# The two products of each RWKV level as 64x64 quadrants of TensorE's array

## The chip, the core and the metric

The kernel runs on one core of a Trainium2 chip, as one launch. The metric is device time in microseconds of an execution; the time of the kernel before is the median of three executions, 812.24 us (811.12 to 812.48). The profile shows one further execution, taken by the hardware profiler.

## The reference

One layer of a streaming encoder over 512 tokens of 1024 features, in fp32:

```
z      = RMSNorm(h) @ w_in                      # columns for RWKV and for attention
y_rwkv = rwkv7(token_shift(z[:, :1792]))        # 8 heads of 64
y_att  = chunk_band_attention(z[:, 1792:])      # 8 heads of 64
h     += concat(y_rwkv, y_att) @ w_out
h     += moe(RMSNorm(h))                        # 32 experts in 4 groups, 2 per token
h     += sigmoid(RMSNorm(h) @ Wg + bg) * (p @ Wp)
out    = RMSNorm(h)
```

The change is in the RWKV part. Its recurrence per head and token is

```
sa    = state @ a_t
state = state * w_t + sa b_t^T + v_t k_t^T      # state is 64x64
y_t   = state @ r_t
```

## The kernel before

The recurrence is computed in chunks of 64 tokens (C = 64, eight chunks). Within a chunk the dependence of each token on the earlier ones is a triangular 64x64 system, whose inverse is needed. Two chunks share one 128x128 matrix as its two diagonal blocks; the off-diagonal blocks are zero. A head pair `p` (four of them, `NP`) has eight such matrices, four tiles of 128 tokens times two heads, in `t_inv` (the inverse so far), `t_inv_t` (its transpose) and `chunk_scores` (the triangular matrices).

The inverse is built by doubling in levels `l` of 1 to 5 (`LV`). A level makes blocks of twice the size right. For each half `s` of the eight matrices (four at a time) it does, in this order: TensorE transposes the inverse so far (L1680, at levels 2 to 5) and multiplies the triangular matrix by it (L1687, the first product, into PSUM bank `s`). ScalarE copies the transposes out (L969) and then the product (L971, into `m_t`). TensorE multiplies the transposed inverse by that (L1657, or L1659 with swapped operands at the last level; the second product, into bank 2 + `s`, function `update`). VectorE copies the result into the inverse where the level's mask is set (L1261).

Each engine runs one instruction list in order. In the lists the halves alternate: first product of half 0, of half 1, second product of half 0, a slot, second product of half 1, a slot. In a slot stands work of other head pairs: step `k` of the sequential state update of pair `p - 1` (TensorE L1497 and L1501, VectorE L1121, later the group norm) and of the preparation of pair `p + 1` (decays, norms, low-rank products). Before the levels of a pair TensorE computes its scores (L1634) and token-row transposes (L1642), after them the products with the finished inverse (L1699) and the chunk matrices (L1704 to L1728). Semaphores pass between the engines: `x_mm` and `x_ready` for the first product and its copy, `tr_mm` and `tt_ready` for the transposes, `d_mm` and `t_ready` for the second product and the masked copy. Each is raised by the last instruction of its four.

Around the stage: the combined projection (L1554) and attention run before it; after it the output projection (L1737), the routing, the sixteen expert passes, whose weights are loaded in a ring of eleven units, and the gated per-layer embedding. The ring's first loads are issued by the sync engine on events at the end of the RWKV stage (`q_mm`, `yr_ready`) and behind it.

The code of the levels, and what calls it:

## Time and profile before

| what | value |
|---|---|
| median of three executions | 812.24 us |
| the profiled execution | 811.52 us |
| its span | 809.6 us |
| mean granted TensorE clock | 0.973 |
| TensorE busy | 723.6 us, 89% of the span |
| VectorE busy | 324.1 us, 40% |
| ScalarE busy | 284.8 us, 35% |
| GpSimd busy | 111.4 us, 14% |

The span is the part of the execution from the first to the last instruction in the trace. A busy time is the time in which at least one instruction of the engine runs; matmuls overlap, so a busy TensorE need not be at its peak. The chain that ended last is followed back from the last instruction, at each step to what released it, or to the instruction before it on its engine; its pieces, in order of time, add up to the span. A line such as L1687 is the line of the kernel's code. An fp32 matmul shows as two matmul records and two weight loads.

### The profile page before, as it was taken

How to read it: one execution, taken by the hardware profiler on the slowest of the kernel's cores; microseconds unless marked ns; L12 is line 12 of the kernel's file. 1: busy time of each engine (PE TensorE's matmuls, PEld its weight loads, DVE VectorE, ACT ScalarE, POOL GpSimd, SP SyncE). 2: the span in 40 equal slices, each digit the busy share in tenths (PEclk: the TensorE clock that was granted, in tenths of full speed). 3: DMA queues.
4: the chain of work that ended last, by engine and by line, in shares of the span. 5: the costliest groups of instructions: out<-in, count | busy, mean ns of one | idle time of the engine just before them, and what ended most of it. 6: DMA issues, size and time to landing. Idle time of an engine off the chain costs nothing.

```text
span 809.6 us, 11573 instructions
## 1 busy us (share of the span) xinstructions
PE 723.6 (89%) x4754; PEld 535.4 (66%) x4754; DVE 324.1 (40%) x645; ACT 284.8 (35%) x508; POOL 111.4 (14%) x132
## 2 busy tenths in 40 slices
PE   3999999999889999998999987999999977786993
PEld 3877777976678787887877874555555543443882
DVE  4323342556456566566331461212112111116465
ACT  7322333246483664843422210101111011026274
POOL 0000010034140102116520001111111111000000
PEclk9999999999999999999999997999999999998997
DMA  9233241110002200000073598999999999997002
GB/s 320 75 104 104 68 135 58 53 53 28 1 1 108 102 1 2 1 9 1 2 285 131 197 405 365 409 420 419 420 419 420 419 421 420 413 404 296 2 26 78
DMA packets 42117, 153.71 MB, mean 190 GB/s; under 512 B 5968, under 2 KB 20048, under 8 KB 29008
## 3 DMA queue, kind: packets, MB, share of 16 engines
q1 hardware_dynamic: 37456, 144.49, 45.2%
q0 software_dynamic: 4608, 8.46, 2.8%
q8 instruction: 39, 0.64, 0.3%
q14 instruction: 14, 0.11, 0.0%
HBM read 148.77 MB, written 12.62 MB: 199 GB/s over the span
## 4 chain that ended last, share of the span: by engine, by line
PE 62%; DMA 12%; DVE 9%; ACT 9%; issue 5%; SPq 3%; DVEq 0%; POOL 0%; POOLq 0%; ACTq 0%
PE psum L1554 11%; PE psum L1831 10%; DMA arena<-w_in 8%; PE psum L1737 5%; PE psum L1847 5%; PE psum L1687 3%; PE psum L1550 3%; PE psum L1773 3%; PE psum L1915 2%; SPq L613 2%; PE psum L1634 2%; PE psum L1657 2%; ACT parts L894 2%; ACT L833 2%; DVE arena L1261 1%
## 5 line engine op out<-in xcount | busy, mean ns | idle before, releaser
L1831 PE MATMUL psum<-arena 128*64 128x256 f32 x1024 | 118.8, 390 | 15.8 <-DMA arena<-w_in 15.0
L1554 PE MATMUL psum<-parts 128*128 128x512 f32 x528 | 126.3, 398 | 3.5 <-DVE parts L1188 2.2
L1554 PEld LDWEIGHTS psum<-parts 128*128 128x128 f32 x528 | 99.7, 190 | 29.0 <-issue 8.4
L1831 PEld LDWEIGHTS psum<-arena 128*64 128x64 f32 x1024 | 76.0, 141 | 62.8 <-issue 17.3
L1847 PE MATMUL psum<-arena 128*64 128x512 f32 x256 | 60.2, 613 | 8.1 <-ACT arena L1029 8.1
L1025 ACT ACTIVATE arena<-psum,arena 128x256 f32<-128x256 f32 x16 | 7.6, 474 | 161.7 <-PE psum L1831 161.7
L1387 DVE SCALAR_TENSOR_TENSOR arena<-psum,arena 128x256 f32<-128x256 f32 x16 | 7.7, 484 | 129.6 <-ACT arena L1025 129.6
L1183 DVE TENSOR_TENSOR parts<-arena,parts 128x2048 fp32r<-128x2048 f32 x13 | 29.8, 2292 | 61.1 <-ACT parts L894 61.1
L1261 DVE COPY_PREDICATED arena<-arena,psum 128x512 f32<-128x512 uint32 x40 | 29.4, 736 | 48.9 <-PE psum L1657 40.1
L1915 PE MATMUL psum<-parts 128*128 128x512 f32 x192 | 47.1, 406 | 1.4 <-DVE parts L1444 1.4
L833 ACT ACT_TABLE_LOAD x37 | 47.5, 1283 | 1.4 <-PEq L1988 0.7
L1737 PE MATMUL psum<-parts 128*128 128x512 f32 x192 | 46.6, 398 | 1.2 <-ACT arena L986 1.2
L1687 PE MATMUL psum<-arena 128*128 128x128 f32 x320 | 43.0, 277 | 1.2 <-PE psum L1642 1.2
L1915 PEld LDWEIGHTS psum<-parts 128*128 128x128 f32 x192 | 37.2, 196 | 10.1 <-DVE parts L1444 1.8
L1847 PEld LDWEIGHTS psum<-arena 128*64 128x64 f32 x256 | 17.7, 139 | 39.5 <-issue 28.4
L1737 PEld LDWEIGHTS psum<-parts 128*128 128x128 f32 x192 | 35.5, 188 | 9.5 <-ACT arena L986 1.4
L1687 PEld LDWEIGHTS psum<-arena 128*128 128x128 f32 x320 | 39.1, 192 | 3.6 <-issue 3.5
L1773 PE MATMUL psum<-arena 128*128 128x128 f32 x192 | 28.2, 293 | 8.6 <-DVE arena L1452 5.1
L1657 PEld LDWEIGHTS psum<-arena 128*128 128x128 f32 x256 | 31.6, 192 | 6.2 <-issue 3.8
L1773 PEld LDWEIGHTS psum<-arena 128*128 128x128 f32 x192 | 24.4, 195 | 16.4 <-issue 11.7
L1392 DVE COPY arena<-psum 128x512 f32<-128x512 f32 x16 | 11.1, 691 | 60.0 <-PE psum L1847 60.0
L1657 PE MATMUL psum<-arena 128*128 128x128 f32 x256 | 34.1, 277 | 1.0 <-ACT arena L971 1.0
(252 smaller groups left out, 1080.2 us busy)
## 6 DMA issues: line engine op xcount, KB each, us to landing
arena<-w_in SPq DMA_DIRECT2D x64, 1024.0 KB, 23.8
arena<-w2e_in SPq DMA_DIRECT2D x32, 1024.0 KB, 24.0
arena<-w_in_in SPq DMA_DIRECT2D x13, 1024.0 KB, 5.6
arena<-w_out_in SPq DMA_DIRECT2D x2, 2048.0 KB, 11.1
arena<-gate_w_in SPq DMA_DIRECT2D x4, 1024.0 KB, 21.1
arena<-y_rows SPq DMA_DIRECT2D x8, 512.0 KB, 8.8
arena<-x_in SPq DMA_DIRECT2D x4, 512.0 KB, 4.9
arena<-bias_in SPq DMA_DIRECT2D x8, 256.0 KB, 2.9
```

Of the source, the lines that this page charges most:

```text
L833: act.preload_act_table_set(functions)
L1183: dve.tensor_tensor(slab_lo[:, n % 2], slabs[:, n % RING], slab_hi[:, n % 2].bitcast(F32), ALU.subtract).then_inc(slab_lo_ready, 1)
L1261: dve.copy_predicated(dst, level_mask(l).unsqueeze(1).to_broadcast([P, 4, P]), bank(2 + s).rearrange("p (m t) -> p m t", t=P)).then_inc(t_ ...
L1550: ins = pe.matmul(zb[:, 0:SLAB], h[:, k, what[1] * P:(what[1] + 1) * P], w[:, n % 2, k, :], start=first, stop=last)
L1554: ins = pe.matmul(zb, w[:, n % 2, k, c:c + P], h[:, k, :], start=first, stop=last)
L1657: ins = pe.matmul(bank(2 + s)[:, n * P:(n + 1) * P], t_inv_t[:, i, :], m_t[:, i, :], start=True, stop=True)
L1687: ins = pe.matmul(bank(s)[:, n * P:(n + 1) * P], score(2 * s + n // 2, n % 2, B_SIDE, A_ROW), t_inv[:, 4 * s + n, :], start=True, stop=True)
L1737: ins = pe.matmul(bank(o), y, w, start=(start and x == 0), stop=(stop and x == 2))
L1773: ins = pe.transpose(bank(b0 + g)[:, (k % 4) * P:(k % 4 + 1) * P], rows[:, k:k + (P - 1) * KD + 1:KD], ident)
L1831: ins = pe.matmul(bank(2 + s)[64 * e:64 * e + 64, m * DE:(m + 1) * DE], x_slot_t[:, k, 64 * e:64 * e + 64], unit(i, m)[:, e, k, :], start= ...
L1847: ins = pe.matmul(bank(5 + n)[64 * e:64 * e + 64, :], hid_t[:, k, 64 * e:64 * e + 64], unit(i, 2)[:, e, k, n * 512:(n + 1) * 512], start=( ...
L1915: ins = pe.matmul(bank(4 + 2 * (t % 2) + n), rows[:, t, k, :], w, start=(k == 0 and x == 0), stop=(k == KD - 1 and x == 2))
```

## The change

The two products work on the two diagonal 64x64 blocks of each matrix in place of the whole 128x128 matrix. Each matmul becomes two, one with partitions 0 to 63 and columns 0 to 63 of its operands, one with partitions and columns 64 to 127. The result of block `a` of half `s` goes to PSUM bank `b + (s ^ a)`, partitions of block `a`, so the two blocks of one half lie in different banks and the banks 0 to 3 are used as before. The order alternates: for each of the four matrices block `s` first, then block `1 - s`. The copies behind them, ScalarE's L971 and VectorE's L1261, are split in two: one instruction per block, each on 64 partitions with 4 x 64 elements, the semaphore raised by the second. Transposes, the copies of transposes, the products with the finished inverse and all else stay.

```diff
--- before.py
+++ after.py
@@ -527,6 +527,16 @@
             return lambda s: m[:, 4 * s:4 * s + 4, :]
 
         B_SIDE, K_SIDE, A_ROW, R_ROW = 0, 1, 0, 1
+
+        CHUNK_ROWS = (slice(0, C), slice(C, 2 * C))
+
+        def block_of(b, s, a, n, count=1):
+
+            return bank(b + (s ^ a))[CHUNK_ROWS[a], n * C:(n + count) * C]
+
+        def blocks_of(b, s, a):
+
+            return block_of(b, s, a, 0, 4).rearrange("p (m t) -> p m t", t=C)
 
         SPLIT_ORDER = ("y4", "y5", "y6", "y7", "y0", "y1", "w4", "w5", "w6", "w7", "w0", "w1", "w2", "y2", "w3")
 
@@ -968,7 +978,9 @@
                             act.wait_ge(tr_mm, 2 * m + s + 1)
                             act.activation(mats(t_inv_t)(s), bank(4 + s).rearrange("p (m t) -> p m t", t=P), ACT.Copy).then_inc(tt_ready, 1)
                         act.wait_ge(x_mm, 2 * m + s + 1)
-                        act.activation(mats(m_t)(s), bank(s).rearrange("p (m t) -> p m t", t=P), ACT.Copy).then_inc(x_ready, 1)
+                        for a in range(2):
+                            ins = act.activation(m_t[CHUNK_ROWS[a], 4 * s:4 * s + 4, CHUNK_ROWS[a]], blocks_of(0, s, a), ACT.Copy)
+                        ins.then_inc(x_ready, 1)
                     for s in range(2):
                         slot(2 * (l - 1) + s, p - 1 if p else None, p + 1 if p + 1 < NP else None)
                 for s in range(2):
@@ -1258,7 +1270,10 @@
                     for s in range(2):
                         dve.wait_ge(d_mm, 2 * m + s + 1)
                         dst = mats(t_inv if l < LV else t_inv_t)(s)
-                        dve.copy_predicated(dst, level_mask(l).unsqueeze(1).to_broadcast([P, 4, P]), bank(2 + s).rearrange("p (m t) -> p m t", t=P)).then_inc(t_ready, 1)
+                        for a in range(2):
+                            where = level_mask(l)[CHUNK_ROWS[a], CHUNK_ROWS[a]].unsqueeze(1).to_broadcast([C, 4, C])
+                            ins = dve.copy_predicated(dst[CHUNK_ROWS[a], :, CHUNK_ROWS[a]], where, blocks_of(2, s, a))
+                        ins.then_inc(t_ready, 1)
                         slot(2 * (l - 1) + s, p - 1 if p else None, p + 1 if p + 1 < NP else None)
                 dve.wait_ge(rp_mm, p + 1)
                 dve.tensor_tensor(tiled(r_eff), tiled(bank(2)), ar_dec[p][:, :, R_ROW, :], ALU.add).then_inc(rp_ready, 1)
@@ -1653,10 +1668,9 @@
                         pe.wait_ge(tt_ready, 2 * m + s + 1)
                     for n in range(4):
                         i = 4 * s + n
-                        if l < LV:
-                            ins = pe.matmul(bank(2 + s)[:, n * P:(n + 1) * P], t_inv_t[:, i, :], m_t[:, i, :], start=True, stop=True)
-                        else:
-                            ins = pe.matmul(bank(2 + s)[:, n * P:(n + 1) * P], m_t[:, i, :], t_inv_t[:, i, :], start=True, stop=True)
+                        for a in (s, 1 - s):
+                            left, right = (x[CHUNK_ROWS[a], i, CHUNK_ROWS[a]] for x in ((t_inv_t, m_t) if l < LV else (m_t, t_inv_t)))
+                            ins = pe.matmul(block_of(2, s, a, n), left, right, start=True, stop=True)
                     ins.then_inc(d_mm, 1)
 
                 for l in range(1, LV + 1):
@@ -1684,7 +1698,9 @@
                         else:
                             pe.wait_ge(tt_ready, 2 * LV * p + s + 1)
                         for n in range(4):
-                            ins = pe.matmul(bank(s)[:, n * P:(n + 1) * P], score(2 * s + n // 2, n % 2, B_SIDE, A_ROW), t_inv[:, 4 * s + n, :], start=True, stop=True)
+                            for a in (s, 1 - s):
+                                ins = pe.matmul(block_of(0, s, a, n), score(2 * s + n // 2, n % 2, B_SIDE, A_ROW)[CHUNK_ROWS[a], CHUNK_ROWS[a]],
+                                                t_inv[CHUNK_ROWS[a], 4 * s + n, CHUNK_ROWS[a]], start=True, stop=True)
                         ins.then_inc(x_mm, 1)
                     for s in range(2):
                         if (l, s) != (1, 0):
```

## Rows read from the trace of the kernel before

**Rows 1.** The page, parts 1 and 4: busy time; shares of the chain.

```profile
PE 723.6 (89%) x4754; PEld 535.4 (66%) x4754; DVE 324.1 (40%) x645; ACT 284.8 (35%) x508; POOL 111.4 (14%) x132
...
PE 62%; DMA 12%; DVE 9%; ACT 9%; issue 5%; SPq 3%; DVEq 0%; POOL 0%; POOLq 0%; ACTq 0%
```

**Rows 2.** Busy time by engine in one stretch, with instructions, clock, DMA.

```profile
core 0: us, PE busy (x) PEld busy (x) DVE busy (x) ACT busy (x) POOL busy (x), PEclk, DMA share, GB/s
218.00:413.00 195.00, 180.58 (x1572) 155.34 (x1572) 113.12 (x213) 112.46 (x207) 50.50 (x42) 1.00 0.08 27
```

**Rows 3.** Groups by line, TensorE, 205 to 415 us: busy, mean, idle before.

```profile
L1687 PE MATMUL psum<-arena 128*128 128x128 f32 x320 | 43.0, 277 | 1.2 <-PE psum L1642 1.2
L1657 PE MATMUL psum<-arena 128*128 128x128 f32 x256 | 34.1, 277 | 1.0 <-ACT arena L971 1.0
...
L1659 PE MATMUL psum<-arena 128*128 128x128 f32 x64 | 8.6, 281 | 0.8 <-ACT arena L971 0.8
```

**Rows 4.** Chain (start, us, what): first and last group, pairs 0 to 3.

```profile
218.08 1.13 PE psum L1687 x8
...
248.57 0.91 PE psum L1659 x8
...
267.09 1.13 PE psum L1687 x8
...
302.18 0.89 PE psum L1659 x8
...
319.20 1.13 PE psum L1687 x8
...
354.28 0.89 PE psum L1659 x8
...
371.30 1.13 PE psum L1687 x8
...
393.17 0.91 PE psum L1657 x8
```

**Rows 5.** The chain, pair 2: transposes, then half-array products behind the levels.

```profile
328.20 0.44 PE psum L1680 x4
...
357.21 1.02 PE psum L1704 x16
...
359.37 0.87 PE psum L1714 x16
360.24 1.09 PE psum L1718 x16
361.33 0.22 PE psum L1725 x4
...
363.98 0.59 PE psum L1642 x4
```

**Rows 6.** Groups by line, VectorE, 205 to 415 us.

```profile
L1261 DVE COPY_PREDICATED arena<-arena,psum 128x512 f32<-128x512 uint32 x40 | 29.4, 736 | 48.9 <-PE psum L1657 40.1 <-PE psum L1659 8.4
...
L1269 DVE SCALAR_TENSOR_TENSOR arena<-arena,psum 128x128 f32<-128x128 f32 x32 | 8.6, 342 | 5.0 <-PE psum L1718 5.0
```

**Rows 7.** Groups by line, ScalarE, 205 to 415 us.

```profile
L971 ACT ACTIVATE arena<-psum 128x512 f32<-128x512 f32 x40 | 23.8, 595 | 12.2 <-PE psum L1687 12.1
...
L977 ACT ACTIVATE arena<-psum 128x256 f32<-128x256 f32 x16 | 4.9, 380 | 3.4 <-PE psum L1699 3.4
```

**Rows 8.** Waits of TensorE, whole span: total us, times, longest.

```profile
PE psum L1657 <- ACT arena L971: 1.0, 2, 0.8
```

**Rows 9.** The chain: a copy in pair 3, and expert weights.

```profile
376.28 2.25 DVE arena L1119
...
679.44 32.38 DMA arena<-w_in
```

**Rows 10.** One line's instructions: duration ns min/median/max, first and last start.

```profile
L1672 PE MATMUL psum<-arena x64: 222/275/276, 219.0 to 373.9; 128*128 128x64 f32 x64
```

## The prediction

> **What bounds the kernel now.** I read the page first: TensorE is busy 723.6 us of the span, and the chain that ended last is 62% TensorE [rows 1]. The changed code runs only in the RWKV stage, so the next view is the busy time in that stretch, 218 to 413 us [rows 2]: TensorE 180.58 us of 195.00 at a granted clock of 1.00, the upper of its two levels (2.4 GHz), VectorE 113.12, ScalarE 112.46. The reader is to see that TensorE is nearly full there and the two others have room. The groups by line then size what the change touches [rows 3]: 320 matmul records of the first product and 256 + 64 of the second, 43.0 + 34.1 + 8.6 = 85.7 us of TensorE's time. Each fp32 matmul leaves two records, so these are 160 matmuls of each product, four to a group, 40 groups of each.
>
> Busy time isn't yet path. The chain in order of time tells which groups set the end. I counted in it the pieces of these two products: 10 in head pair 0, 13 each in pairs 1 and 2, 11 in pair 3, so 47 of the 80 groups [rows 4]. (In pair 2 a fourteenth, near 338 us, ends together with the VectorE work beside it, which pair 1's chain takes in its place; I leave it out.) Between them the chain goes through transposes, ScalarE's copies and table loads, and VectorE's predicated copies.
>
> **The change part by part.** *Removed and added on TensorE.* A group of four 128x128 products with 128 moving columns takes 0.89 us [rows 4]: eight records of 0.111 us. It becomes eight 64x64 products with 64 moving columns, sixteen records. No row shows a 64x64 tile. The nearest are half-array products with 128 moving columns: sixteen records that alternate between the two column halves take 0.87 us, and four that alternate between the two row halves 0.22 us [rows 5]. One record per 0.055 us is half the 0.111 us of a full one, so two halves run beside each other nearly perfectly, in either direction. The new products differ in moving 64 columns, and in lying on the diagonal, apart in rows and in columns. If pairs overlap and time goes with columns, a group is half of 0.87, 0.44 us; if no record comes faster than every 0.055 us, it is 0.87. I take 0.44, since both half-array forms overlap. The gain is 0.45 us a group, 47 x 0.45 = 21.2 us.
>
> *Added on TensorE: changes of tile shape.* The transposes between the products, and the other products in the slots, stay 128x128, so each level now changes shape three times into quadrants and three times out. The trace shows such changes elsewhere [rows 5]. The first sixteen records of column halves after a 128x128 group take 1.02 us, later ones 0.87: 0.15 more. The first sixteen of row halves take 1.09 against 4 x 0.22 = 0.88: 0.20. Four transposes after another shape take 0.59, after the same shape 0.44: 0.15. So I count 0.15 into quadrants (64 weight columns), 0.15 into transposes, 0.20 into 128-column products, and nothing where TensorE waits for another engine ahead of the change. On the chain that leaves for pair 0 five changes into quadrants, one into transposes, two into full products (1.30 us); for pairs 1 and 2 seven, two and two each, and 0.05 before the products with the finished inverse, where the rest falls into a gap that is there now (1.80 us each); for pair 3 seven, three and one (1.70 us). Sum 6.6 us for 41 changes. Bounds: 0.07 each, half of the smallest seen, as half the rows and columns are in use, to 0.20: 2.9 to 8.2 us.
>
> *Copies split in two.* VectorE's predicated copy of 512 elements takes 736 ns [rows 6]. Two of 256, on 64 partitions each, replace it. A 128-element operation that reads PSUM takes 342 ns, so an element costs (736 - 342) / 384 = 1.03 ns and a start 211 ns; back to back these take 8.6 / 32 = 0.27 us each, so 0.07 overlaps. Two halves then cost 2 x (0.211 + 0.263) - 0.07 = 0.88, 0.14 us more (0.21 without overlap, 0.07 if a second start overlaps too). The chain crosses 19 such copies: 2.7 us, bounds 1.3 to 4.0. On ScalarE one copy of 512 takes 595 ns; two of 256 back to back are busy 4.9 / 8 = 0.61 us [rows 7]. I take 0.05 more (0.02 to 0.10) at 9 crossings: 0.45 us, bounds 0.2 to 0.9. No copy waits on anything new: the semaphore is raised by the second half as before by the whole. Behind the longer copies stand, on VectorE, the state additions of the previous pair and the preparation of the next, on ScalarE the other evacuations; TensorE waits for these, and those that count are in the 28 crossings.
>
> *What hides, and what is late next.* The other 33 groups lie beside ScalarE's table loads or VectorE's preparation and gain nothing. In pair 3 the chain through a level stays TensorE, VectorE's copy, its two additions, TensorE; the second half's product, now shorter, drops further off it. ScalarE's evacuation of the first product is covered by the other half's transposes and product before its reader comes: 0.44 + 0.89 us now, 0.59 + 0.59 = 1.18 then, against 0.65 for the two copies and 0.28 for the end of the last record (277 ns [rows 3]). So 0.25 us stay to spare; in the whole kernel the second product waited only 1.0 us for this copy [rows 8]. In pair 3 a small copy of VectorE takes 2.25 us in the chain [rows 9]; the shift in time may give or cost 0.5 us there.
>
> *Downstream.* The stage ends at 413 us; the longest DMA piece of the chain, expert weights, is 32.38 us near 680 us [rows 9]. The first of these loads are issued on events of this stage and the next, so they move with it, and I take the gain as arriving whole.
>
> Sum: -21.2 + 6.6 + 2.7 + 0.45 = -11.4 us. The profiled execution took 811.52 us (span 809.6), 0.7 under the median of 812.24; it becomes 800.1, and the median 800.8. With overlap as assumed the bounds are: best -21.2 - 1.0 (a 64-column record ends 0.05 us sooner, 222 against 275 ns [rows 10], at 19 crossings) + 2.9 + 1.3 + 0.2 = -17.8; worst -21.2 + 8.2 + 4.0 + 0.9 = -8.1. Own range 794.5 to 804.
>
> **The rivals.** *A, slower: records come no faster.* Place: each of the 47 groups. If a record costs 0.055 us whatever its columns, because issue or the array limits it, or because diagonal quadrants don't overlap, a group keeps 0.87 us and gains 0.02; the 9.75 us of shape changes and copies remain: -0.9 + 9.75 = +8.9, 821.1 us. It decides from a gain under 9.75 / 47 = 0.21 us on, a group of 0.68 us, 0.043 us a record. For it: no stream of records that I read is faster than 0.055 us. Against: both streams at that rate are explained by 128 columns in two halves. The Trainium skill has a rule of this kind (TensorE: Matmul & The Clock Gate, section Step-by-step: what each phase is for): with hardware decode off, the sequencer's microcode spends about 62 ns on each MATMUL. By that, an estimate, a group would be 16 x 0.062 = 0.99 us and the sum 47 x 0.10 + 9.75 = +14.5. The trace speaks against the rule as a bound here, since its sixteen records in 0.87 us [rows 5] are faster than 62 ns each.
>
> *B: changes into and out of quadrants cost more.* At 0.30 us in place of 0.16 the 41 changes cost 5.7 us more: -5.7, 806.5 us. For it: no row shows a change into a quadrant. Against: column halves and row halves cost nearly alike.
>
> *C: the time doesn't move.* The gain goes to waits that become late: were each of the 40 second products held up 0.3 us by ScalarE's split copies, that would be 12 us, 812.8 us. Against: the 0.25 us to spare above, and the waits of now.
>
> **How the numbers follow.** Forecast 0.66, A 0.13, B 0.14, C 0.07. A measurement of this kernel tells a change from none at about 0.2%, 1.6 us. Forecast and B are faster; C is half within 0.2% and half faster: faster 0.83, same 0.04, slower 0.13. The range takes the forecast's own 794.5 to 804 and goes up past B to 808; A stays outside.
>
> **What would show it.** Right: a group of sixteen records in about 0.45 us, the records of a diagonal pair some nanoseconds apart; transposes behind it at 0.59; two half copies 0.88 us together; the RWKV stage 11 us shorter, later stages as long as before; granted clock 1.00 in the stage. Wrong: groups at 0.87 (A), gaps of 0.3 us at each change (B), idle of TensorE that ends with ScalarE's half copies (C). A granted clock that falls in the stage, with a less filled array, would be none of these.

## The result, and the profile after

The changed kernel takes 807.0 us in the median of four executions (806.42 to 809.11), the kernel before, measured beside it, 811.99 (811.12 to 812.48): a ratio of 0.9943, with a 95% interval of 0.9928 to 0.9959. It is faster by 5.0 us. The forecast was 800.8, a gain of 11.4, and less than half of that came. 807.0 lies in the upper part of the stated range, 804 to 808, which had been added for rival B. (Timed again in the last experiment, ten executions: 808.95 against 812.24, 0.9959, 0.9934 to 0.9983.)

The page of the kernel after, busy time and shares of the chain, against [rows 1]:

```profile
PE 707.4 (88%) x5394; PEld 505.6 (63%) x5394; DVE 331.5 (41%) x685; ACT 292.2 (36%) x548; POOL 111.4 (14%) x132
...
PE 58%; ACT 15%; DMA 8%; DVE 8%; issue 5%; SPq 5%; DVEq 0%; POOL 0%; POOLq 0%; ACTq 0%
```

TensorE is busy 16.2 us less; ScalarE's share of the chain rose from 9% to 15%. The groups by line in the stage, after (219 to 411 us), against [rows 3, 6, 7]; the columns are busy us, mean ns of one, idle time ahead with what ended it:

```profile
L1275 DVE COPY_PREDICATED arena<-arena,psum 64x256 f32<-64x256 uint32 x80 | 35.4, 442 | 36.9 <-PE psum L1673 35.8
L982 ACT ACTIVATE arena<-psum 64x256 f32<-64x256 f32 x80 | 30.0, 375 | 4.8 <-PE psum L1702 4.2
L1702 PE MATMUL psum<-arena 64*64 64x64 f32 x640 | 27.3, 224 | 1.7 <-PE psum L1657 1.2
L1673 PE MATMUL psum<-arena 64*64 64x64 f32 x640 | 26.8, 223 | 7.0 <-ACT arena L982 6.8
```

The two products fell from 85.7 to 54.1 us of TensorE. The copies behind them rose: ScalarE's from 23.8 to 30.0 us (0.75 us for a group's two against 0.595), VectorE's from 29.4 to 35.4 (0.885 against 0.735). TensorE's waits for ScalarE's copy ahead of the second product rose from 1.8 us [rows 3] to 6.8.

How a level runs where the change works, from the chain of waits after, pair 3 (start us, us, what):

```profile
379.28 0.61 PE psum L1702 x16
379.89 0.59 PE psum L1694 x4
380.48 0.61 PE psum L1702 x16
381.09 0.50 PE psum L1673 x15
381.58 0.02 issue
381.61 0.44 DVE arena L1275
382.05 0.01 issue
382.06 0.45 DVE arena L1275
```

The reader is to see a first product with the change of shape in it at 0.61 us, transposes behind quadrants at 0.59, a second product behind a first at 0.50 (15 of its records), and VectorE's two halves end to end. Each is within 0.06 us of the price that the forecast gave it. Pairs 1 and 2 look different. The chain after, pair 1:

```profile
276.72 0.69 ACT arena L869
277.41 0.49 ACT arena L979
277.89 0.26 ACT arena L982
278.15 0.01 issue
278.17 0.38 ACT arena L982
278.55 0.02 issue
278.57 0.60 ACT arena L979
...
279.92 1.28 ACT L843
...
290.91 0.39 ACT arena L982
...
291.34 0.68 PE psum L1673 x15
```

From 276.7 to 291.3 us the path is ScalarE alone: copies of transposes (L979), the two half copies (L982), table loads (L843) and, in the lines left out, the exponentials of the next pair. In the whole of pair 1 the chain holds 25.9 us of ScalarE, against 3.9 before; in pair 2 the same.

The table gives the length of each pair (from its first product to the next pair's; the last to the end of ScalarE's copies of the chunk matrices, L986 in the kernel before), worked out from the starts in each trace, with the runs told of below. A star marks a pair in which the granted clock was under 1.00 (0.93 to 0.97); such a pair is not read. The last column is how long VectorE's two small copies of pair 3 took, L1119 in the kernel before, of which more below.

| kernel | us of an execution | pair 0 | 1 | 2 | 3 | stage | copies |
|---|---|---|---|---|---|---|---|
| before | 811.5 | 49.01 | 52.11 | 52.10 | 42.08 | 195.3 | 3.38 |
| after | 809.1 | 48.75 | 52.04 | 52.05 | 38.90 | 191.7 | 0.39 |
| after_again | 811.8 | 49.63* | 52.03 | 52.02 | 38.88 | 192.6 | 0.39 |
| after_timed | 810.2 | 48.74 | 52.04 | 52.03 | 40.14 | 193.0 | 2.59 |
| one_copy | 802.3 | 48.99* | 50.91* | 50.05 | 37.46 | 187.4 | 0.39 |
| after_one_act | 803.9 | 47.42 | 50.05 | 50.03 | 37.47 | 185.0 | 0.39 |
| act_halves | 813.7 | 49.65 | 53.09 | 53.05 | 42.67 | 198.5 | 3.35 |
| act_columns | 812.5 | 49.18 | 52.28 | 52.29 | 43.83* | 197.6 | 3.37 |
| one_each | 794.1 | 44.98 | 48.76 | 48.78 | 36.50 | 179.0 | 0.67 |
| after_one_dve | 804.8 | 45.36 | 51.07 | 51.06 | 37.65 | 185.1 | 0.95 |
| both_one | 793.9 | 43.50 | 48.22 | 48.23 | 35.85 | 175.8 | 0.95 |
| dve_halves | 814.1 | 50.42 | 53.88 | 53.89 | 43.02 | 201.2 | 3.07 |
| wide_both | 798.7 | 45.63 | 49.82 | 49.82 | 37.15 | 182.4 | 0.68 |
| first_only | 809.7 | 49.23* | 51.95 | 51.97 | 40.11 | 193.3 | 0.38 |
| second_only | 814.8 | 49.52 | 53.93* | 52.74 | 43.83* | 200.0 | 3.35 |
| before_shift | 809.7 | 49.02 | 52.11 | 52.12 | 40.62 | 193.9 | 0.98 |
| after_shift | 807.4 | 48.74* | 52.03 | 52.03 | 39.97 | 192.8 | 2.42 |

From before to after the stage lost 3.6 us: 0.3 in pair 0, 0.1 in pairs 1 and 2 together, 3.2 in pair 3 (1.9 in after_timed). What follows it took as long as before, 396.2 and 396.1 us. The profiled execution shows only 2.4 of the 5.0 us, as it was the longest of its four, 2.1 above their median. One place of that can be seen, ahead of the stage; busy time by engine after; the last three numbers are the granted clock, the DMA share and GB/s:

```profile
200.00:219.47 19.47, 15.87 (x120) 11.64 (x117) 7.65 (x16) 6.88 (x21) 4.12 (x6) 0.82 0.00 1
```

Here the clock was 0.82 on the mean, between the two levels, and the stage began 1.4 us later than before, 219.47 against 218.08.

### The profile page after: what moved, and what is told of

The parts are those of the page before. It is cut to its first block, busy times and chain, and to the rows that moved or that the text cites. A ratio compares the mean times of both kernels' runs of the same rounds, so it can differ in the third digit from the quotient of the medians.

```text
span 807.3 us, 12933 instructions
## 1 busy us (share of the span) xinstructions
PE 707.4 (88%) x5394; PEld 505.6 (63%) x5394; DVE 331.5 (41%) x685; ACT 292.2 (36%) x548; POOL 111.4 (14%) x132
## 4 chain that ended last, share of the span: by engine, by line
PE 58%; ACT 15%; DMA 8%; DVE 8%; issue 5%; SPq 5%; DVEq 0%; POOL 0%; POOLq 0%; ACTq 0%
PE psum L1569 11%; PE psum L1847 11%; PE psum L1753 5%; PE psum L1863 5%; SPq L623 4%; DMA arena<-w_in 4%; ACT L843 3%; PE psum L1565 3%; PE psum L1789 3%; PE psum L1931 2%; PE psum L1649 2%; ACT arena L982 2%; ACT parts L904 2%; PE psum L1603 1%; PE psum L1702 1%
## 5 line engine op out<-in xcount | busy, mean ns | idle before, releaser
L1847 PE MATMUL psum<-arena 128*64 128x256 f32 x1024 | 121.1, 395 | 13.0 <-DMA arena<-w_in 12.0
L1569 PEld LDWEIGHTS psum<-parts 128*128 128x128 f32 x528 | 98.6, 188 | 29.4 <-issue 9.2
L1863 PE MATMUL psum<-arena 128*64 128x512 f32 x256 | 58.5, 598 | 8.0 <-ACT arena L1041 8.0
L1275 DVE COPY_PREDICATED arena<-arena,psum 64x256 f32<-64x256 uint32 x80 | 35.4, 442 | 36.9 <-PE psum L1673 35.8
L1789 PE MATMUL psum<-arena 128*128 128x128 f32 x192 | 27.9, 290 | 10.4 <-DVE arena L1467 7.5
L1789 PEld LDWEIGHTS psum<-arena 128*128 128x128 f32 x192 | 24.2, 195 | 18.3 <-issue 14.0
L1673 PEld LDWEIGHTS psum<-arena 64*64 64x64 f32 x640 | 21.9, 134 | 18.9 <-ACT arena L982 15.7
L804 POOL DMA_INDIRECT arena<-token_rows,arena x16 | 16.4, 1027 | 121.2 <-DVE arena L1402 108.8
L1673 PE MATMUL psum<-arena 64*64 64x64 f32 x640 | 26.8, 223 | 7.0 <-ACT arena L982 6.8
L982 ACT ACTIVATE arena<-psum 64x256 f32<-64x256 f32 x80 | 30.0, 375 | 4.8 <-PE psum L1702 4.2
```

The costliest lines, as they stand in the source:

```text
L982: ins = act.activation(m_t[CHUNK_ROWS[a], 4 * s:4 * s + 4, CHUNK_ROWS[a]], blocks_of(0, s, a), ACT.Copy)
L1275: ins = dve.copy_predicated(dst[CHUNK_ROWS[a], :, CHUNK_ROWS[a]], where, blocks_of(2, s, a))
L1569: ins = pe.matmul(zb, w[:, n % 2, k, c:c + P], h[:, k, :], start=first, stop=last)
L1673: ins = pe.matmul(block_of(2, s, a, n), left, right, start=True, stop=True)
L1789: ins = pe.transpose(bank(b0 + g)[:, (k % 4) * P:(k % 4 + 1) * P], rows[:, k:k + (P - 1) * KD + 1:KD], ident)
L1847: ins = pe.matmul(bank(2 + s)[64 * e:64 * e + 64, m * DE:(m + 1) * DE], x_slot_t[:, k, 64 * e:64 * e + 64], unit(i, m)[:, e, k, :], start= ...
```

## The experiments

Three theories. S: ScalarE's two half copies cost more than a whole one and hold the levels. V: VectorE's two do. N: ScalarE's own stream (evacuations, exponentials, table loads) was level with TensorE already, so pairs 1 and 2 could not gain much whatever the copies cost. The first runs asked about ScalarE.

**one_copy.** The first product's blocks go to the two banks of a half in an order in which one instruction can take them all. Both products of half `s` now write banks `2 * s` and `2 * s + 1`. The diff is cut to the copy:

```diff
-for a in range(2):
-    ins = act.activation(m_t[CHUNK_ROWS[a], 4 * s:4 * s + 4, CHUNK_ROWS[a]], blocks_of(0, s, a), ACT.Copy)
-ins.then_inc(x_ready, 1)
+act.activation(m_blocks[:, s], psum[:, 2 * s:2 * s + 2, 0:2 * C].rearrange("p x (j t) -> p x j t", t=C), ACT.Copy).then_inc(x_ready, 1)
```

> The changed kernel with the blocks of the first product placed so that one ScalarE copy on all 128 partitions, 256 elements each, takes them (two PSUM banks per half, m_t packed); the second product and VectorE's two copies stay. Theory S (ScalarE's two half copies, 0.76 us end to end, made ScalarE the bound of pairs 0 to 2): the copy takes 0.39 us, pairs 1 and 2 fall from 52.0 us to 48 to 50, pair 0 from 48.8 to 47 or 48, pair 3 stays near 37.5; the whole 800 to 804 us. Rival V (VectorE's two copies, 0.9 us, hold the levels): pairs 0 to 2 stay within 0.5 us of the changed kernel, 806 to 807 us. Rival N (the ends of pairs 1 and 2 hang on ScalarE's chain of norm and table loads, level with TensorE already in the kernel before): at most 1 us per pair, 804 to 806 us.

Measured: 802.5 us in the median of four against 812.5 for the kernel before beside it, a ratio of 0.987 (0.9825 to 0.9915). Its copy of 128x256 takes 0.38 us for a group, half of the two. Pair 2 fell by 2.0 us, pair 3 by 1.4.

**after_one_act.** The changed kernel with one of ScalarE's two copies; that of the lower blocks is left out, and `m_t` is cleared once ahead of the stage (not in the cut):

```diff
-for a in range(2):
+for a in range(1):
     ins = act.activation(m_t[CHUNK_ROWS[a], 4 * s:4 * s + 4, CHUNK_ROWS[a]], blocks_of(0, s, a), ACT.Copy)
```

> The changed kernel with the second of ScalarE's two half copies left out (the lower block of the first product isn't copied, m_t is cleared once instead), so 0.38 us less ScalarE work per half and level. Theory S: as one_copy, pairs 1 and 2 at 48 to 50 us, TensorE's waits for the copy nearly gone. Rival V: pairs 0 to 2 as in the changed kernel (48.8, 52.0, 52.0). Rival N: 51 us or more for pairs 1 and 2.

Measured: pairs 1 and 2 at 50.05, the same as pair 2 of one_copy. S holds: 0.38 us less of ScalarE per group and 2.0 us less per pair, while TensorE's and VectorE's work stayed. This run keeps the PSUM banks of the changed kernel and one_copy doesn't, so the equal pairs also say that the other banks cost nothing. But both stop at 50.05, with VectorE's half copies now 6.7 us of the chain in each of these pairs, which left V open.

**act_halves and act_columns.** The kernel before, 128x128 products, with ScalarE's copy in two: by partition halves, as the change has it, or by column halves on all 128 partitions. In act_halves the off-diagonal blocks of `m_t` are cleared once; the diffs are cut to the copies.

```diff
# act_halves
+for a in range(2):
+    ins = act.activation(m_t[CHUNK_ROWS[a], 4 * s:4 * s + 4, CHUNK_ROWS[a]], bank(s)[CHUNK_ROWS[a], :].rearrange("p (m t) -> p m t", t=P)[:, :, CHUNK_ROWS[a]], ACT.Copy)
# act_columns
+for half in range(2):
+    ins = act.activation(m_t[:, 4 * s + 2 * half:4 * s + 2 * half + 2, :], bank(s)[:, half * 2 * P:(half + 1) * 2 * P].rearrange("p (m t) -> p m t", t=P), ACT.Copy)
```

> The kernel before, whole 128x128 products, with ScalarE's copy of the first product alone split in two, one per diagonal block on 64 partitions (one PSUM bank for both; m_t is cleared once). Theory S: the two run end to end, 0.76 us against 0.60, since the same engine's copies on 128 partitions overlap and those on different partition halves don't; pairs 1 and 2 grow by 0.5 to 1.5 us each, the kernel by 1 to 3 us. If the two PSUM banks of the changed kernel are what keeps them apart, they overlap here: 0.64 us together.

> The kernel before with ScalarE's copy of the first product split by matrices, two copies of 128 partitions and 256 elements. Theory S: they overlap, 0.26 to 0.28 us from start to start and 0.64 us together, as line 977 does; pairs grow by 0.1 to 0.4 us. If two copies never overlap behind a matmul, 0.76 us as in the changed kernel.

Measured, the group by line of act_halves and then that of act_columns:

```profile
L983 ACT ACTIVATE arena<-psum 64x256 f32<-64x256 f32 x80 | 30.0, 375 | 10.9 <-PE psum L1700 10.4
```

```profile
L972 ACT ACTIVATE arena<-psum 128x256 f32<-128x256 f32 x80 | 26.3, 383 | 12.7 <-PE psum L1689 12.7
```

One instruction is about as long in both (375 and 383 ns), and half the partitions save nothing. But two of them are busy 0.75 us on different partition halves and 0.66 on the same partitions: on the same partitions the second starts 0.1 us before the first ends, on different halves it doesn't. The bank isn't the reason, as both kernels read one bank per group. Nor is it the width of the copy or its runs of 64 columns, as the kernel after shows:

```profile
277.31 0.59 ACT L979 ACTIVATE arena<-psum 128x512 f32<-128x512 f32 x1
277.78 0.76 ACT L982 ACTIVATE arena<-psum 64x256 f32<-64x256 f32 x2
...
278.57 0.60 ACT L979 ACTIVATE arena<-psum 128x512 f32<-128x512 f32 x1
```

The first half copy, on partitions 0 to 63, starts 0.1 us before the copy of transposes ahead of it ends. The copy of transposes behind the second half, on partitions 64 to 127, starts 0.03 us after that has ended. So the overlap goes where the first partition changes, and a split takes it from the next copy too. In the pairs at full clock the split by columns costs 0.2 us each, that by partitions 0.6 to 1.0, 3.2 us in the stage, where the forecast had 0.45.

**one_each.** one_copy, and VectorE's copy in one instruction too (the diff, against the changed kernel, is cut to that copy): upper half from one bank, lower half from the other, and the level's mask, zero off the diagonal blocks, keeps the rest out.

```diff
-for a in range(2):
-    where = level_mask(l)[CHUNK_ROWS[a], CHUNK_ROWS[a]].unsqueeze(1).to_broadcast([C, 4, C])
-    ins = dve.copy_predicated(dst[CHUNK_ROWS[a], :, CHUNK_ROWS[a]], where, blocks_of(2, s, a))
-ins.then_inc(t_ready, 1)
+where = level_mask(l).rearrange("p (j t) -> p j t", t=C).unsqueeze(1).to_broadcast([P, 4, 2, C])
+dve.copy_predicated(dst.rearrange("p m (j t) -> p m j t", t=C), where, psum[:, 2 * s:2 * s + 2, 0:4 * C].rearrange("p j (m t) -> p m j t", t=C)).then_inc(t_ready, 1)
```

> As one_copy, but VectorE's two half copies become one predicated copy again, of 512 elements on 128 partitions that takes the upper half's columns from one bank and the lower half's from the other. Its price should be the 0.735 us of the kernel before, against 0.90 us for the two halves: 0.15 us less at each crossing. In one_copy the chain crosses VectorE's copies in 6, 8, 8 and 3 groups of the four pairs, 25 in all. If VectorE's split copies are what is left on the path, the stage shortens by about 25 x 0.15 = 3.7 us more and the time goes to about 799 us. If ScalarE's own stream (evacuations, exponentials, table loads), which was level with TensorE already before, bounds pairs 1 and 2, these stay at 50.05 us and only pairs 0 and 3 gain, 1.3 us together: 801 us.

Measured: 794.95 us in the median of four against 810.24, a ratio of 0.9818 (0.9769 to 0.9866). It beats both kernels. Groups by line of one_each:

```profile
L1278 DVE COPY_PREDICATED arena<-arena,psum 128x512 f32<-128x512 uint32 x40 | 29.3, 733 | 36.5 <-PE psum L1677 36.1
...
L987 ACT ACTIVATE arena<-psum 128x256 f32<-128x256 f32 x40 | 15.3, 384 | 4.7 <-PE psum L1706 4.3
```

VectorE's copy costs what it cost before the change. Pair 2 fell by 1.27 us against one_copy, the eight groups expected at 0.16, and pair 3 by 0.96, twice the three groups expected: V holds a part of its own. It is more than expected: the time is 4 us under the 799 of V, and the stage is 5.95 us shorter than in after_one_act, whose pairs all ran at full clock, against 3.7 expected; pair 0 alone gave 2.4 for its six groups.

**after_one_dve, both_one.** The changed kernel with one of VectorE's two copies, and with one on each engine (the diff of after_one_act, on VectorE's loop and on both); what the lower blocks would need is left out.

> The changed kernel with only the upper of VectorE's two half copies, the lower half of the inverse stays without its level updates: 0.44 us less for each group on VectorE. The changed kernel's chain crosses these copies in 6, 2, 2 and 3 groups of the four pairs. If ScalarE's two copies hold the levels of pairs 1 and 2 (theory S), these pairs lose no more than 2 x 0.44 = 0.9 us each and stay above 51 us, and pairs 0 and 3 lose up to 2.6 and 1.3 us. If VectorE's copies hold them (rival V), each of the 10 groups of pairs 1 and 2 counts and they fall by 2 us or more, to 50 us, as with one of ScalarE's copies left out.

> The changed kernel with only the upper half copy on ScalarE and on VectorE, so that the lower half of the inverse is left without its updates: the quadrants with the least evacuation. Against the changed kernel with one of ScalarE's copies left out (pairs of 47.4, 50.05, 50.04 and 37.5 us), 0.45 us less at 6, 8, 8 and 3 groups: if nothing else waits, the pairs come to 44.7, 46.4, 46.4 and 36.1 us. If ScalarE's stream of exponentials and table loads, level with TensorE in the kernel before, is the next bound (rival N), pairs 1 and 2 stop well above that, at 48 us or more.

Measured: after_one_dve took 1.0 us from pairs 1 and 2 each, 3.4 from pair 0 and 1.25 from pair 3. Pairs 1 and 2 come out just past S's bound of 0.9, far from V's 2, and the chain there holds 25.7 us of ScalarE, as without the edit (25.9); pair 0 gave more than the 2.6 us expected. both_one left them at 48.2 us, N's side of the line: 1.8 us above the 46.4 expected if nothing else waits, with ScalarE's part of the chain at 15.7 us.

**dve_halves.** The kernel before with VectorE's copy in partition halves: one term of the forecast alone.

> The kernel before, 128x128 products, with VectorE's predicated copy split in two by partition halves: this is one term of the forecast alone. The forecast charged 0.14 us at 19 crossings, 2.7 us in all; with the 0.15 us that the changed kernel's rows show it is 2.9 us. If VectorE's split copies hold more than that (rival V), each of the 40 groups counts, 6 us.

Measured: the stage is 5.9 us longer, twice the forecast's term, V's number. The price is the forecast's (the groups by line give 0.885 us for two); the count is not. The chain of dve_halves, end of pair 2:

```profile
355.25 1.17 PE psum L1672 x8
...
356.45 0.43 DVE arena L1273
356.88 0.01 issue
356.89 0.45 DVE arena L1273
357.34 0.03 issue
357.37 0.69 DVE arena L1188
358.06 0.60 DVE arena L1189
...
359.14 0.46 DVE arena L1273
359.59 0.04 issue
359.64 1.16 PE psum L1712 x8
```

And the kernel before at the same place (its second group is in [rows 4]):

```profile
352.26 1.16 PE psum L1659 x8
353.42 0.86 PE psum L1507 x2
...
355.17 2.04 PE psum L1699 x16
```

Before, VectorE's copies lay here beside TensorE's two groups and the products with the finished inverse, and were in no chain. Split, they took the path, with two operations of the next pair's preparation between them: 5.55 us from the last level's product to the end of the products with the finished inverse (355.25 to 360.80), where there were 4.95 (352.26 to 357.21). The chain of dve_halves crosses 25 of the 40 groups, which at 0.15 us is 3.75; the rest of the 5.9 was followed at this one place only.

**wide_both.** Quadrants with the copies of the kernel before, 512 columns in one instruction on each engine, so that only TensorE's part of the change is left, apart from the PSUM banks, which are those of one_copy. VectorE's copy is that of one_each; ScalarE's:

```diff
+act.activation(mats(m_t)(s).rearrange("p m (j t) -> p m j t", t=C), psum[:, 2 * s:2 * s + 2, 0:4 * C].rearrange("p j (m t) -> p m j t", t=C), ACT.Copy).then_inc(x_ready, 1)
```

> The quadrants of both products as in the changed kernel, with the copies of the kernel before: each engine takes all 512 columns of a group in one instruction, the upper half from one bank and the lower half from the other. Against the kernel before only TensorE's part of the change is left: the forecast's two terms for it are -21.2 us for 47 groups and +6.6 us for 41 changes of shape, -14.6 us. If these two terms were right and the split copies alone took the rest (theories S and V together), the stage shortens by 13 to 16 us, the time is 795 to 799 us, ScalarE's copies take 0.60 us and VectorE's 0.735 us. If the quadrants themselves are worth less on the path than forecast (rival N: ScalarE's stream, level with TensorE before, becomes the bound of pairs 1 and 2 even with whole copies), pairs 1 and 2 stay at 50.5 us or more and the stage gains 10 us or less.

Measured: 797.8 us in the median of four against 812.1, a ratio of 0.9825 (0.9794 to 0.9855). The stage lost 12.9 us, at the edge of the 13 to 16 of S and V together; pairs 1 and 2 stand at 49.82, under the 50.5 of N as it was put. The forecast's own terms for TensorE, by pair (10 x 0.45 - 1.30, and so on), were -3.2, -4.05, -4.05 and -3.25; measured -3.4, -2.3, -2.3 and -4.9. Pairs 1 and 2 fall 1.8 us short each, and ScalarE shows why. Its instructions before, pair 1, from the first copy of transposes to that of two levels later (start us, us, engine, instruction; in brackets the idle time ahead):

```profile
276.72 0.59 ACT L969 ACTIVATE arena<-psum 128x512 f32<-128x512 f32 x1
277.46 0.60 ACT L971 ACTIVATE arena<-psum 128x512 f32<-128x512 f32 x1 [0.16 <-PE psum L1687]
...
278.80 0.60 ACT L971 ACTIVATE arena<-psum 128x512 f32<-128x512 f32 x1 [0.24 <-PE psum L1687]
...
284.24 0.60 ACT L969 ACTIVATE arena<-psum 128x512 f32<-128x512 f32 x1 [0.38 <-PE psum L1680]
285.13 0.60 ACT L971 ACTIVATE arena<-psum 128x512 f32<-128x512 f32 x1 [0.30 <-PE psum L1687]
...
289.62 0.57 ACT L969 ACTIVATE arena<-psum 128x512 f32<-128x512 f32 x1
```

These four gaps, 1.08 us in 12.90, are all the idle time marked in the stretch. In pair 2 they are 1.07 us in 12.89. The same stretch in wide_both:

```profile
272.97 0.59 ACT L979 ACTIVATE arena<-psum 128x512 f32<-128x512 f32 x1
...
284.93 0.58 ACT L979 ACTIVATE arena<-psum 128x512 f32<-128x512 f32 x1
```

It takes 11.96 us, and no gap is marked: the gain here was the gaps, and with ScalarE's work as it is no more could be had. After the change it takes 12.73 (277.31 to 290.04), again without a gap; 0.155 us more in each of four groups' copies makes up 0.62 of the 0.77. one_each is the opposite test: TensorE's and VectorE's work is that of wide_both, ScalarE's copy is 0.21 us shorter per group, and pairs 1 and 2 are 1.05 us shorter each. So N is right in the mechanism, and both of its numbers were missed, 50.5 us or more for these pairs and 10 us or less for the stage.

**first_only, second_only, after_again.** One product as quadrants with its engine's split copies, the other as before; and the changed kernel once more.

```diff
# first_only has the first of these lines, second_only the second
+ins = pe.matmul(block_of(0, s, a, n), score(2 * s + n // 2, n % 2, B_SIDE, A_ROW)[CHUNK_ROWS[a], CHUNK_ROWS[a]], t_inv[CHUNK_ROWS[a], 4 * s + n, CHUNK_ROWS[a]], start=True, stop=True)
+ins = pe.matmul(block_of(2, s, a, n), left, right, start=True, stop=True)
```

> Only the first product as quadrants, with ScalarE's two half copies; the second product and VectorE's one copy as in the kernel before. By the forecast's terms: 29 of the 47 groups, -13.1 us, about 4.3 us of shape changes and 0.45 us of copies, -8 us. With the price that act_halves measured for the two copies in the kernel of 128x128 products (+3.2 us in the stage) in place of 0.45 us: -5.6 us in the stage. If ScalarE's two copies hold the levels (theory S), pairs 1 and 2 gain less than 1 us each and TensorE's waits for these copies grow to several us.

> Only the second product as quadrants, with VectorE's two half copies; the first product and ScalarE's one copy as in the kernel before. By the forecast's terms: 18 of the 47 groups, -8.1 us, about 3 us of shape changes and 2.7 us of copies, -2.4 us. With the price that dve_halves measured (+5.9 us in the stage) in place of 2.7 us: +0.8 us in the stage, no gain at all.

> The changed kernel once more, unchanged: whether the lengths of its four pairs (48.75, 52.04, 52.05, 38.90 us) are those of every execution or of the one profiled. If they belong to the kernel, pairs 1 and 2 agree within 0.1 us, and only the stretch ahead of the stage, which ran at a lower granted clock in the first profile (0.82 from 200 us to the stage's start), may differ.

Measured: first_only took 2.0 us from the stage, all of it in pair 3, whose two small copies took 0.38 us in place of 3.38; that alone is worth 1.6 to 1.8 us, by the runs told of next. Pairs 1 and 2 gained 0.15 each, with 24.8 us of ScalarE in their chains. Even the lower of the two numbers expected was too hopeful, but S's line (under 1 us) held, and TensorE waited 4.2 us for ScalarE's copy (1.8 before). second_only is slower in both pairs that ran at full clock, by 0.5 (pair 0) and 0.6 (pair 2): this half of the change, with VectorE's split copies, loses time. after_again gave 52.03, 52.02 and 38.88 us for pairs 1 to 3, within 0.03 us of the first execution; pair 0, at a lower clock, was 0.9 longer.

**before_shift, after_shift, after_timed.** One thing in the table asked for more runs: pair 3 is short wherever its two small copies are. The rows that show why, before, and then after; VectorE's copies and GpSimd's split of the output weights (start us, us, engine, instruction):

```profile
376.14 2.34 POOL L752 TENSOR_TENSOR parts<-arena,parts 128x1024 fp32r<-128x1024 f32 x1
...
376.16 3.38 DVE L1119 COPY arena<-arena 64x64 f32<-64x64 f32 x2
```

```profile
376.96 0.39 DVE L1131 COPY arena<-arena 64x64 f32<-64x64 f32 x2
...
377.16 2.41 POOL L762 TENSOR_TENSOR parts<-arena,parts 128x1024 fp32r<-128x1024 f32 x1
```

Before, the copies come 0.02 us behind the start of a GpSimd subtraction and take 3.38 us; after, they come 0.2 us ahead of one. Theory G: this meeting made pair 3's gain. The test shifts GpSimd alone, the first run in the kernel before, the second in the changed one:

```diff
# before_shift
+chain(copy(w_out_hi[:, 4, 0:512], w_out[:, 4, 0:512]))
# after_shift
+for _ in range(2):
+    chain(copy(w_out_hi[:, 4, :], w_out[:, 4, :]))
 for row in (4, 5, 6, 7, 0, 1, 2):
     split_w(row)
```

> The kernel before, with one more GpSimd copy of 128x512 (about 0.69 us, of a row that is copied again right behind it) ahead of the output projection's weight splits in pair 3; nothing else moves. In the kernel before, VectorE's two small state copies of pair 3 start at 376.16 us, 0.02 us behind a GpSimd subtraction of 2.34 us, and take 3.38 us; in the changed kernel they start 0.2 us ahead of one and take 0.39. Theory G: this meeting with GpSimd, not the quadrants, is what pair 3 gained. Then the copies here fall into GpSimd's shorter copy, take about 1.0 us, pair 3 goes from 42.08 to about 39.7 us, and the time falls by 2.4 us with no product changed. If pair 3's gain is TensorE's (the forecast's terms, 3.25 us), pair 3 stays at 42.1 us here.

> The changed kernel, with two more GpSimd copies of 128x1024 (2.26 us) at the same place, so that the subtraction of 2.68 us runs when VectorE's two small copies of pair 3 come. By theory G they take about 2.5 us in place of 0.39, pair 3 goes from 38.9 to about 41 us, and the changed kernel loses about 2.1 us. If GpSimd has no part in it, pair 3 stays at 38.9 us.

> The changed kernel unchanged, timed beside the two others on the same chip: about 0.994 of the kernel before, 5 us faster. By theory G before_shift comes to within 3 us of it, and after_shift lies 2 us above it.

Measured, ten executions each: before_shift 809.34 us (0.9952, 0.9924 to 0.9980), after_shift 809.41 (0.9958, 0.9934 to 0.9982), after_timed 808.95 (0.9959, 0.9934 to 0.9983), the kernel before 812.24. The kernel before with one more GpSimd copy of 0.62 us comes within 0.4 us of the whole change, closer than the intervals can tell apart. Its copies took 0.98 us, as expected, and pair 3 fell by 1.46 for 2.40 us less of them, where 2.4 was expected. Its profile shows 1.4 of the 2.9 us in the stage; where the rest lies isn't shown. The unchanged changed kernel can meet the subtraction as well, in after_timed:

```profile
376.70 2.59 DVE L1131 COPY arena<-arena 64x64 f32<-64x64 f32 x2
...
376.89 2.34 POOL L762 TENSOR_TENSOR parts<-arena,parts 128x1024 fp32r<-128x1024 f32 x1
```

Its copies took 2.59 us and pair 3 40.14: 1.24 us more of the pair for 2.20 more of copies. In after_shift it is 1.07 for 2.03 (2.42 and 39.97), and the two medians are 0.5 us apart, not 2. So G is right, but for 0.53 to 0.61 us of the pair for each us of copies, not for all of it as I had put it: of pair 3's 3.2 us in the first profile 1.6 to 1.8 are the meeting's.

What decides is finer than the 0.2 us. The single copies in the 17 traces show it: one that starts at least 8 ns behind the start of a GpSimd instruction ends 0.04 to 0.08 us behind that instruction's end; one that starts ahead of it, or up to 4 ns behind, takes its own 0.16 to 0.19 us. The 3.38 us are such a pair, 2.37 behind the subtraction and 1.00 behind the instruction after it. In the changed kernel the second copy came 1 ns behind the subtraction's start (after), 3 ns ahead of it (after_again) and 8 ns behind it (after_timed, held). So the meeting isn't a property of the changed kernel: about 10 ns decided it in these three executions.

## Why the prediction was right in part, and wrong in size

The stage's -3.6 us in the profile is three things. TensorE alone: before to wide_both is -12.9, of which the copies of pair 3 make about 2.7 x 0.6 = 1.6, so -11.3; forecast -14.6. The split copies: wide_both to after is +9.3; forecast +3.15. The meeting with GpSimd: the 1.6 us set apart (the copies in the changed kernel are another 0.3 us shorter); forecast none, within 0.5. In the kernel of 128x128 products ScalarE's split alone cost 3.2 us and VectorE's alone 5.9, together 9.1, close to these 9.3; the forecast had 0.45 and 2.7. So without the meeting -2.0 us stand against -11.4, and the 9.4 between them are 3.3 of TensorE, 3.2 of VectorE's copies and 2.7 of ScalarE's, all but 0.2.

That 807.0 is inside the range is luck. The range went past 804 for rival B, changes of shape at 0.30 us, which did not happen, and the meeting with GpSimd helped. Timed again, the median was 808.95, outside it.

**Quadrant groups, changes of shape: right.** 0.47 to 0.50 us for a group without a change ahead, 0.61 with one, 0.59 for transposes, as in the fences above. Rival A is out: records come every 0.03 us. Rival B is out: the changes into quadrants and into transposes cost 0.11 to 0.15 us; those into 128-column products were not read one by one. One reading was wrong: in [rows 10] both durations belong to one form, and 222 ns is the first record of each sixteen, not one of fewer columns. It entered the best bound only, and the new records do take 223 to 224 ns.

**VectorE's copies: the price right, the count wrong.** 0.885 to 0.90 us for two against 0.88 forecast. But I charged it at the 19 crossings of the chain of the kernel before, 2.7 us, and dve_halves measured 5.9. That is as much as if each of the 40 groups paid 0.15 us (6.0). A copy that grows takes the path in places where it lay hidden. The 0.07 us of overlap that the price allowed, from copies on 128 partitions, was not there, the second half starts 0.01 us after the first ends; a half was shorter instead, 442 ns against the 474 of my price, which hid it. The Trainium skill has a rule for this (VectorE: DVE Perf Modes, section Two Vector instructions with no wait between them): an instruction that starts in another group of 32 partitions than the one before it, in an input or the output, is held until that has finished. The trace agrees, by the 0.01 us above.

**ScalarE's copies: the price wrong.** I read 0.65 us from pairs of 128x256 copies that overlap [rows 7]; on different partition halves they don't, and two take 0.75 to 0.77 us. act_halves and act_columns separate the two cases. The term was 0.45 us; alone it measured 3.2.

**"So 0.25 us stay to spare": the step that failed.** It set ScalarE's two half copies alone against the 1.18 us that TensorE spends on the other half's transposes and product. In that window ScalarE also copies the transposes, 0.60 us. Both together are 1.36 us against 1.20 (0.59 + 0.61) of TensorE: there is no cover, and a level's front runs at ScalarE's pace. With that price, this step carries 6.0 of the 9.4 us: ScalarE's copies, and TensorE's gain that ran into ScalarE. From the busy time of the stage, 112 us of 195, I had read that "the two others have room"; in the two levels shown of pair 1 it had 1.08 us in 12.90. This is where rival C belongs, which I gave 0.07: it named the mechanism and priced it at 12 us. Its sign was seen, as TensorE's waits for ScalarE's copies rose from 1.8 to 6.8 us; its price was not, as the split copies cost 9.3 us on both engines together.

**TensorE's term: right in pairs 0 and 3, too large in 1 and 2.** -3.4 against -3.2, and -4.9 + 1.6 = -3.3 against -3.25; but -2.3 against -4.05 in the other two, where ScalarE's gaps were all that could be gained.

**Pair 3's small copies: seen, and too small.** [Rows 9] show 2.25 us of them in the chain, and I wrote that a shift may give or cost 0.5 us. It gave 1.6 to 1.8 in one execution and 0.4 to 0.5 in another (0.8 us less of copies, after_timed).

**Downstream: right.** What follows the stage took as long (396.2 and 396.1 us), so the stage's gain arrives whole.

The Trainium skill states the outcome as a rule: TensorEngine Tiling (Array Packing), section PSUM Bottleneck, says that tiling speeds up TensorE and not the evacuation of PSUM, that the copy may become the bottleneck, and that one PSUM access should take several tiles of a bank. The runs agree: 9.3 of 11.3 us went to the evacuation, and one access for both tiles, here from two banks, brought them back.

## What to carry to other kernels

When products get smaller, price their evacuation first: place the pieces so that one instruction on all 128 partitions takes them together, the upper half from one bank and the lower from another. A cover must be counted with everything that the covering engine has to run in that window, and an engine's room with its gaps in that stretch, not its busy share of the stage. A copy that gets longer is paid at more places than the old chain crosses it. And a gain of a few us can come of a meeting of two other engines that the change happens to shift: shift it on purpose in the kernel before, and see what stays.

## What was not expected of the hardware

Halving the partitions of a ScalarE copy and keeping its 256 columns saved nothing (375 against 383 ns), and two such copies on different partition halves run end to end (0.75 us) where two on the same partitions overlap by 0.1 us (0.66). The next copy from PSUM that starts at partition 0 again loses its overlap too (0.03 us after, against 0.1 before the end). A predicated copy on VectorE whose columns alternate between two banks costs what one from a single bank does (733 against 736 ns). Sixteen records of 64x64 quadrants on the diagonal come in 0.47 us, one per 0.03 us. A VectorE copy of 64x64 within SBUF takes 0.19 us, but one that starts behind the start of a GpSimd instruction on 128x1024 ends 0.04 to 0.08 us behind that instruction's end, up to 2.37 us later. Other VectorE work keeps its time beside such instructions (L1121 in pair 3, which reads PSUM: 0.44 us for two at 380.2 us, with a subtraction running). What the two engines share there, no run shows.
